# A hybrid decoder step: the sample group's value products on two column strips instead of four, with the half of each row picked on VectorE

## The chip, the cores and the metric

The kernel runs on one core of a Trainium2 chip. The metric is the device time of one execution in microseconds (us), as the median of several runs. A profile of one further execution comes with it; its times are microseconds from the first instruction of the span.

## What is computed

One step of a one-layer decoder for a prompt of 512 tokens and for eight samples of 8 new tokens each (64 rows), which share all weights. A combined input projection feeds native sparse attention (three branches: compressed blocks, selected blocks, a sliding window) and a short gated convolution; both are normed, projected, and followed by a gated feed-forward layer. Cut to what the change touches, the reference does this for the samples (8 heads, 2 key-value heads, so 4 query heads share the values of one key-value head; head size 64):

```python
s = jnp.einsum('bkgqd,bkqmd->bkgqm', qh, k_sel).astype(jnp.float32) * scale
p_slc = masked_softmax(s, (pos_sel <= q_pos[:, None])[:, :, None])
o_slc = jnp.einsum('bkgqm,bkqmd->bkgqd', p_slc.astype(v_sel.dtype), v_sel)
s = jnp.einsum('bkgqd,blkd->bkgql', qh, kw).astype(jnp.float32) * scale
...
p_win = masked_softmax(s, (dist >= 0) & (dist < WINDOW) & (kw_pos[None, :] >= 0))
o_win = jnp.einsum('bkgql,blkd->bkgqd', p_win.astype(vw.dtype), vw)
```

## The kernel before

The program is straight-line code for five engines, in an order written out by hand; semaphores pass work between them. The eight samples are handled as four pairs (gp = 0 to 3). The 128 rows of a pair are its sample (2), key-value head (2), query head of that head (4) and token (8), so rows 32j to 32j+31 belong to sample j // 2 and key-value head j % 2.

For each pair TensorE (PE) makes the scores of 2048 past keys (16 slots of 128) and of the new keys, then the scores of the 512 window keys (4 slots), turns the masked and exponentiated probabilities so that keys lie on partitions (tiles pT for the selected branch, pTw for the window, pTn for the new keys), and multiplies them with the values. This last step is values(gp), called one turn later: in its loop PE runs values(gp - 1), the compressed scores of pair gp + 1 (L2625), the window scores of pair gp (L2714), the transposes of the probabilities (L2439), two pieces of an adaLN modulation product (L2474) and the selected scores of pair gp + 1 (L2714 again, L2728 for the new keys). values(3) stands among the first steps of the prompt's attention (scores L2801, values L2933), its window half behind one more step of prompt scores.

In values(gp) the selected branch (x = 0) has 16 slots and the window branch (x = 1) has 4. For each slot four matmuls (L2771) take the turned probabilities of 32 rows as weights and the 64 value columns of those rows' key-value head as the streamed operand, and write 64 columns to partitions 32j to 32j+31 of one PSUM bank; four more (L2774) add the new keys. The last of them announces ("O", gp, x). [...]

VectorE waits for ("O", gp, 0) and ("O", gp, 1) in sample_heads (L1973), which scales each row by the inverse of its softmax sum (columns 116 and 117 of the tile small, made by L2035 and L2036 at the end of a loop turn) on its way to the rows buffer, and frees the bank; heads_done (L1979) then tells the SyncE queue that the rows can be stored, and the masked compressed and window scores follow (L1786, L1910). GpSimd waits for ("O", gp - 1, 0) before it gathers the next pair's values (L900, two gathers) and for ("O", gp - 1, 1) before it loads the next window values (L883). ScalarE takes the exponentials (L1234, L1239) and copies the turned probabilities out of PSUM (L1248).

Of the kernel before, what the change touches and what calls it, by code (L numbers as in the profile page):

```python
# [16 lines left out]
ALU = mybir.AluOpType  # L17
# [9 lines left out]
TS = NB * NQ  # L27
TOK = SEQ + TS
HALF = TOK // 2
HD, NH, NKV, G = 64, 8, 2, 4  # L30
# [23 lines left out]
C_ID, C_P8, C_ROPE, C_ROPEC, C_CAUS, C_CMB, C_CM01, C_NEW, C_WIN, C_OVL, C_TRI, C_ONE, C_END = np.cumsum(  # L54
    [0, 128, 8, 80, 16, 512, 124, 124, 256, 512, 32, 900, 128]).tolist()
# [51 lines left out]
def constants():  # L107

    c = np.zeros((128, C_END), np.float32)
    p = np.arange(128)  # L110
    c[:, C_ID:C_ID + 128] = np.eye(128)
    inv = np.float32(500000.0) ** (-np.arange(8, dtype=np.float32) * np.float32(2.0) / np.float32(16))

    def cs(pos):
        ang = pos.astype(np.float32)[:, None] * inv[None, :]
        return np.concatenate([np.cos(ang), np.sin(ang)], 1)

    for t in range(5):
        c[:, C_ROPE + 16 * t:C_ROPE + 16 * t + 16] = cs(t * 128 + p if t < 4 else PAST + p % NQ)
    c[:, C_ROPEC:C_ROPEC + 16] = cs(p * 16 + 31)  # L120
    c[:, C_CAUS + 384:C_CAUS + 512] = np.where(p[None, :] <= p[:, None], 0, NEG)
    n = np.arange(PNC)
    for t in range(4):
        ok = n[None, :] * 16 + 31 <= (t * 128 + p)[:, None]
        c[:, C_CMB + PNC * t:C_CMB + PNC * (t + 1)] = np.where(ok, 0, NEG)
        c[:, C_CM01 + PNC * t:C_CM01 + PNC * (t + 1)] = ok
    b2, q = p // 64, p % 8
    k = np.arange(TS)
    for gp in range(4):
        ok = (k[None, :] // 8 == (2 * gp + b2)[:, None]) & (k[None, :] % 8 <= q[:, None])  # L130
        c[:, C_NEW + 64 * gp:C_NEW + 64 * gp + 64] = np.where(ok, 0, NEG)
    i = np.arange(512)
    c[:, C_WIN:C_WIN + 512] = np.where((4 * (i % 128) + i // 128)[None, :] > q[:, None], 0, NEG)
    j = np.arange(32)
    c[:, C_OVL:C_OVL + 32] = (p[:, None] * 16 < (j[None, :] + 1) * 64) & (p[:, None] * 16 + 32 > j[None, :] * 64)
    t30 = np.arange(NC1)
    c[:, C_TRI:C_TRI + 900] = np.where(t30[None, :] < t30[:, None], -TIE, 0).reshape(1, 900)
    c[:, C_ONE:C_ONE + 128] = 1
    c[:, C_P8:C_ROPE] = (p % 8)[:, None]
    c[:, C_P8 + 1] = 4 * (p % 8) + p // 32  # L140
    return c


# [112 lines left out]
def decoder_kernel(nc, a, o):  # L256
# [4 lines left out]
    with ExitStack() as ctx:  # L261
# [19 lines left out]
        cst = sb("cst", C_END)  # L281
# [3 lines left out]
        pTn = hbuf[0:TS, 4096:4352].rearrange("p (x n) -> p x n", x=2)  # L285
# [3 lines left out]
        pj = proj[:, 0:5 * TEND].rearrange("p (t n) -> p t n", t=5)  # L289
# [70 lines left out]
        small = sb("small", 256)  # L360
# [9 lines left out]
        orow = orows[:, :].rearrange("p (g c n) -> p g c n", g=4, c=3)  # L370
# [104 lines left out]
        def ps(key):  # L475
            return bank[at[key][0]]
# [20 lines left out]
        def frees(ins, key):  # L497
            ins.then_inc(bank_free[at[key][0]], 1)
# [1011 lines left out]
        def _(dve):  # L1510
            steps = [0]

            def link(ins):

                steps[0] += 1
                ins.then_inc(dve_step, 1)
                dve.wait_ge(dve_step, steps[0])
# [322 lines left out]
            for m in range(4):  # L1840
                for h in range(2):
                    key = ("cv", 1, m, h)
# [16 lines left out]
            for m in range(4):  # L1859
                for h in range(2):  # L1860
                    key = ("cv", 2, m, h)
# [107 lines left out]
            def sample_heads(gp, x):  # L1969

                key = ("O", gp, x)
                want_filled(dve, key)
                frees(dve.tensor_scalar(orow[:, gp, 1 + x, :], ps(key)[:, 0:64], small[:, 116 + x:117 + x], None, ALU.mult), key)  # L1973

            def heads_done(gp):

# [10 lines left out]
            for gp in range(4):  # L1987
                more = gp < 3
                if gp:

                    want_filled(dve, ("PT", gp - 1, 5))
                for i in range(4):
                    scores(gp, i)
                nm = cst[:, C_NEW + 64 * gp:C_NEW + 64 * gp + 64]
                link(masked(("Sn", gp), ssb[:, 2048:2112], ps(("Sn", gp))[:, 0:64], nm, 4))
                dve.tensor_reduce(small[:, 112:113], small[:, 104:109], AX, ALU.min).then_inc(s_min, 1)
                frees(masked(("Sn", gp), wsb[:, 512:576], ps(("Sn", gp))[:, 64:128], nm, 20), ("Sn", gp))
                if gp == 0:
                    turn_window(0)
                else:  # L2000
                    if more:
                        turn_page(gp + 1, 0)
                    sample_heads(gp - 1, 0)
                    sample_heads(gp - 1, 1)
                    heads_done(gp - 1)
                if more:
                    cmp_scores(gp + 1)
                for i in range(4):
                    window_scores(gp, i)
                want_emptied(dve, ("Sn", gp))  # L2010
                want_emptied(dve, ("W", gp, 3))
                dve.tensor_reduce(small[:, 113:114], small[:, 120:125], AX, ALU.min).then_inc(s_min, 1)
                if more:
                    cmp_probs(gp + 1)
                    if gp == 0:
                        turn_page(1, 0)
                    turn_page(gp + 1, 1)
                    cmp_groups(gp + 1)
                if gp == 1:
                    norm_inverse(2)  # L2020
                    norm_apply(11)
                if not more:
                    keys_low()
                    queries_low(0)
                    cmp_masked(0)
                    cmp_shifted()
                    dve.wait_ge(bias_loaded, 64)
                    ada_rows(2)
                if more:
                    turn_window(gp + 1)  # L2030
                    cmp_importance(gp + 1)
                    cmp_rank(gp + 1)
                    cmp_select(gp + 1)
                dve.wait_ge(s_exp, 3 * gp + 3)
                link(dve.tensor_tensor(small[:, 114:115], small[:, 114:115], small[:, 119:120], ALU.add))  # L2035
                link(dve.reciprocal(small[:, 116:118], small[:, 114:116]))  # L2036


            def inverse_sums(s):
# [24 lines left out]
            for s in range(NST + 1):  # L2064
# [4 lines left out]
                if s < NST:  # L2069
                    t, _, gs = STEPS[s]  # L2070
                    w = 128 * (t + 1)
                    for k in range(NKV):
                        key = ("pS", s, k)
# [4 lines left out]
                        for j in range(len(gs)):  # L2078
                            c = column(s, k, j)
                            ins = dve.tensor_tensor_reduce(probs(s, k, j), ps(key)[:, w * j:w * j + w], cst[:, C_CAUS + 512 - w:C_CAUS + 512],  # L2080
                                                           -QS, 3e38, ALU.add, ALU.min, pmin[:, c:c + 1])
# [54 lines left out]
            key = ("oT", 4)  # L2136
# [99 lines left out]
            for n in range(2):  # L2236
                cols = slice(512 * n, 512 * n + 512)
                for t in range(6):
# [14 lines left out]
                    if t < 5:  # L2253
                        key, i, P = ("wo", n, t), 5 * n + t, TM[t]
# [13 lines left out]
                    if not n and t == 2:  # L2268
                        dve.wait_ge(wo_high, 3)
                        for k in range(4):  # L2270
                            ins = low(dve, last_lo[:, k], last_raw[:, k], last_hi[k])
# [11 lines left out]
            key = ("hT", 4, 0)  # L2283
# [76 lines left out]
            for p, (f, m) in enumerate(FAST):  # L2360
                key = ("gu", f, m)
# [73 lines left out]
        def _(pe):  # L2435
# [108 lines left out]
            for n in range(4):  # L2544
                ins = turn(ps(("pages",))[:, 8 * n:8 * n + 8], ptq[n])
# [21 lines left out]
            for k in range(8):  # L2567
                j = k // 4
# [5 lines left out]
                for t in range(5):  # L2574
                    key, cols = ("in", 0, t), slice(128 * t, 128 * t + TM[t])
# [11 lines left out]
            for n in range(1, 3):  # L2587
                w = min(512, TEND - 512 * n)
                for kh in range(2):
                    j = 2 * n + kh  # L2590
# [161 lines left out]
            def values(gp):  # L2752
                for i in range(6):
                    want_emptied(pe, ("PT", gp, i))
                for x in range(2):
                    if gp == 3 and x:
                        prompt_scores(1)
                    key = ("O", gp, x)
                    want_free(pe, key)
                    if x:  # L2760
                        pe.wait_ge(win_loaded[1], 32 * (gp + 1))
                    if x:
                        vv = [wnd[:, 1, b, :].rearrange("p (s n) -> p s n", s=4) for b in range(2)]
                        pp, ns, vc = pTw, 4, TVW
                    else:
                        vv = [cache(pe, 18 + 4 * gp + b) for b in range(2)]
                        pp, ns, vc = pT, 16, TVS
                    for s in range(ns):
                        for j in range(4):
                            r, c = slice(32 * j, 32 * j + 32), slice(64 * (j % 2), 64 * (j % 2) + 64)  # L2770
                            pe.matmul(ps(key)[r, 0:64], pp[:, s, r], vv[j // 2][:, s, c], start=s == 0, stop=False)  # L2771
                    for j in range(4):
                        r, c0 = slice(32 * j, 32 * j + 32), vc + 64 * (j % 2)
                        ins = pe.matmul(ps(key)[r, 0:64], pTn[:, x, r], pj[0:TS, 4, c0:c0 + 64], start=False, stop=True)  # L2774
                    fills(ins, key)


# [367 lines left out]
```

## Time and profile before

| | us |
|---|---|
| median of 3 runs | 907.01 |
| lowest and highest run | 903.81, 907.66 |
| span of the profiled execution | 917.5 |

| engine | busy us | share of the span |
|---|---|---|
| PE, matmuls | 851.0 | 93% |
| PE, weight loads (beside the matmuls) | 725.8 | 79% |
| VectorE (DVE) | 624.0 | 68% |
| ScalarE (ACT) | 374.3 | 41% |
| GpSimd (POOL) | 307.3 | 33% |

The profile's page gives the busy time of the engines, the queues of the DMA engines, and a chain of waits: the work that ended last, followed back step by step to what released it. "issue" in the chain or behind an arrow is time in which an engine waited for nothing that the profile shows; "remote" is a releaser that it could not name. The stage of the samples' attention with the four groups of value products lies between about 278 and 372 us.

### The profile page before, as it was taken

The page shows a single profiled execution, that of the slowest core. Times are in us where ns is not written, and L with a number is a line of the kernel's source. Part 1 is how long each engine was busy: PE and PEld are TensorE (multiplying, and loading weights), DVE is VectorE, ACT ScalarE, POOL GpSimd, SP SyncE. Part 2 cuts the span into 40 slices and gives each one's busy share as a digit, 9 for nine tenths or more (in the row PEclk, how much of TensorE's full clock was granted, in tenths as well). Part 3 has the DMA queues.
Part 4 walks back from the last instruction along what each step waited for, and adds up shares of the span by engine and source line. Part 5 has one row for each costly group of instructions (what it writes and reads, how often), then busy time and mean ns, then how long its engine had stood idle before and what let it go on. Part 6 is the DMA issues. An engine that isn't in the chain of part 4 may idle for free.

```text
span 917.5 us, 17109 instructions
## 1 busy us (share of the span) xinstructions
PE 851.0 (93%) x6685; PEld 725.8 (79%) x6685; DVE 624.0 (68%) x1220; ACT 374.3 (41%) x754; POOL 307.3 (33%) x303
## 2 busy tenths in 40 slices
PE   3499999999997789999999998999999999999998
PEld 2366778899994456776777798999999999888886
DVE  2146686388948674668485899988888888434444
ACT  1033262132135434866833664444444446323221
POOL 6456500000003311634400328766677773000000
PEclk9699999999998887999999999999999999999999
DMA  7988922237187987393102554333333324422201
GB/s 207 323 293 320 321 79 75 92 111 262 45 299 259 351 337 275 87 303 108 36 0 92 152 139 123 92 94 92 92 94 93 93 92 165 145 92 93 74 1 52
DMA packets 89167, 138.88 MB, mean 151 GB/s; under 512 B 9268, under 2 KB 59988, under 8 KB 84799
## 3 DMA queue, kind: packets, MB, share of 16 engines
q1 hardware_dynamic: 74866, 96.26, 32.6%
q0 software_dynamic: 9376, 40.31, 12.7%
q10 hardware_dynamic: 4844, 1.21, 0.6%
q8 instruction: 54, 0.88, 0.4%
q14 instruction: 27, 0.21, 0.1%
HBM read 130.58 MB, written 11.31 MB: 155 GB/s over the span
## 4 chain that ended last, share of the span: by engine, by line
PE 74%; DVE 10%; issue 8%; ACT 4%; POOL 2%; another core or an unknown queue 1%; DVEq 0%; POOLq 0%; ACTq 0%
PE bank L2445 17%; PE bank L2447 17%; PE bank L2446 16%; PE bank L2513 4%; PE bank L2439 4%; PE bank L2801 2%; PE bank L2474 2%; PE bank L2714 2%; PE bank L2933 2%; PE bank L2454 2%; PE bank L2455 2%; PE bank L2965 2%; PE bank L2771 1%; DVE ring_lo L535 1%
## 5 line engine op out<-in xcount | busy, mean ns | idle before, releaser
L2445 PE MATMUL bank<-s,ring_hi 128*128 128x288 f32 x620 | 184.1, 297 | 4.5 <-DVE ring_lo L535 4.5
L2446 PE MATMUL bank<-s,ring_lo 128*128 128x288 f32 x620 | 182.9, 295 | 0.0
L2447 PE MATMUL bank<-s,ring_hi 128*128 128x288 f32 x620 | 182.3, 294 | 0.0
L2445 PEld LDWEIGHTS bank<-s,ring_hi 128*128 128x128 f32 x620 | 116.2, 187 | 5.4 <-DVE ring_lo L535 5.3
L2447 PEld LDWEIGHTS bank<-s,ring_hi 128*128 128x128 f32 x620 | 116.8, 188 | 0.0
L2446 PEld LDWEIGHTS bank<-s,ring_lo 128*128 128x128 f32 x620 | 116.4, 188 | 0.0
L535 DVE TENSOR_TENSOR ring_lo<-mem,ring_hi 128x512 fp32r<-128x512 f32 x84 | 106.6, 1304 | 2.1 <-POOL mem L987 1.8
L535 DVE TENSOR_TENSOR dn_w<-wring,dn_w 128x2048 fp32r<-128x2048 f32 (+1 forms) x11 | 23.1, 2097 | 65.8 <-ACT dn_w L532 65.8
L2445 PE MATMUL bank<-dn_w,dn_hi 128*128 128x512 f32 x160 | 62.2, 389 | 0.0
L2446 PE MATMUL bank<-dn_w,dn_lo 128*128 128x512 f32 x160 | 62.2, 389 | 0.0
L2447 PE MATMUL bank<-dn_w,dn_hi 128*128 128x512 f32 x160 | 62.2, 389 | 0.0
L900 POOL DMA_INDIRECT arena<-in_cache_k_slc,idx x8 | 7.9, 991 | 162.0 <-PE bank L2447 152.0
L2445 PE MATMUL bank<-hhi,ws 128*128 128x288 f32 x192 | 56.8, 296 | 0.0
L2447 PE MATMUL bank<-h1hi,ws 128*128 128x288 f32 x192 | 56.6, 295 | 0.0
L2446 PE MATMUL bank<-h1hi,ws 128*128 128x288 f32 x192 | 56.5, 294 | 0.0
L532 ACT CAST dn_w<-wring 128x2048 fp32r<-128x2048 f32 (+1 forms) x11 | 19.3, 1757 | 83.0 <-PE bank L2447 83.0
L535 DVE TENSOR_TENSOR ring_lo<-wring,ring_hi 128x512 fp32r<-128x512 f32 x71 | 52.6, 746 | 0.5 <-ACT ring_hi L532 0.5
L532 ACT CAST ring_hi<-mem 128x512 fp32r<-128x512 f32 x84 | 50.0, 616 | 6.9 <-POOL mem L979 2.3
L979 POOL TENSOR_TENSOR mem<-wring 128x512 f32<-128x512 f32 x20 | 27.1, 1357 | 53.8 <-PE bank L2447 30.1
L532 ACT CAST ws<-wring 128x1024 fp32r<-128x1024 f32 (+2 forms) x18 | 21.8, 1247 | 48.4 <-PE bank L2455 27.2
L891 POOL DMA_INDIRECT arena<-in_cache_k_cmp,idq x32 | 30.6, 955 | 28.0 <-DVE uvT L1605 15.1
L532 ACT CAST ring_hi<-wring 128x512 fp32r<-128x512 f32 x71 | 39.8, 616 | 0.0
(448 smaller groups left out, 2127.4 us busy)
## 6 DMA issues: line engine op xcount, KB each, us to landing
wring<-in_w_gu SPq DMA_DIRECT2D x44, 512.0 KB
wring<-in_w_ada SPq DMA_DIRECT2D x16, 1024.0 KB
wring<-in_w_in SPq DMA_DIRECT2D x10, 1024.0 KB
wring<-in_w_down SPq DMA_DIRECT2D x10, 1024.0 KB
wring<-in_w_ada SPq DMA_DIRECT2D x16, 512.0 KB
proj<-in_x_prompt SPq DMA_DIRECT2D x4, 512.0 KB
mem<-in_state_k_win POOLq DMA_DIRECT2D x8, 256.0 KB
mem<-in_state_v_win POOLq DMA_DIRECT2D x8, 256.0 KB
```

Source lines behind the costliest of these rows:

```text
L532: return copy(dst, src)
L535: return eng.tensor_tensor(dst, src, hi.bitcast(F32), ALU.subtract)
L891: pool.indirect_dma_start(cring[:, slot_of(i), 512 * n:512 * n + 512], None, a[name].rearrange("l n (c i s) k d -> (l n c i) (s k d)", i=4 ...
L979: ins = pool.tensor_tensor(dst, block_of(f, 0), block_of(f, 1), ALU.subtract)
L2439: return pe.transpose(dst, src, ident[0:P, 0:P])
L2445: pe.matmul(dst, sh, ml, start=first and k == 0, stop=False)
L2446: pe.matmul(dst, sl, mh, start=False, stop=False)
L2447: ins = pe.matmul(dst, sh, mh, start=False, stop=last and k == len(pairs) - 1)
L2454: pe.matmul(dst, s, ml, start=first and k == 0, stop=False)
L2455: ins = pe.matmul(dst, s, mh, start=False, stop=last and k == len(pairs) - 1)
L2474: ins = pe.matmul(ps(key)[32 * j:32 * j + 32, :], cT[:, 32 * kk:32 * kk + 32], w[:, j, :], start=kk == 0, stop=kk == 7)
L2513: ins = pe.matmul(dst, w1v[:, u % 2, j].rearrange("p r h -> p (r h)"), x[:, j // 2, j % 2], start=j == 0, stop=j == 7)
```

## The change

The weights of a value product become 64 columns wide: both key-value heads of one sample, on one of two column strips of PE (partitions 0 to 63 for the first sample of the pair, 64 to 127 for the second). The streamed operand becomes the values of both key-value heads, 128 columns. Every row then has the products with both heads' values side by side in its bank; one half of them is the wanted one. VectorE picks it: two columns of constants hold 1 where a row belongs to key-value head 0 or 1 and 0 elsewhere, four columns of small (170 to 173) hold the inverse sums multiplied with them, and sample_heads scales the left half with the first and adds the right half times the second. The waits, the banks and their order, and the gathers stay as they are.

```diff
--- before.py
+++ after.py
@@ -138,6 +138,8 @@
     c[:, C_ONE:C_ONE + 128] = 1
     c[:, C_P8:C_ROPE] = (p % 8)[:, None]
     c[:, C_P8 + 1] = 4 * (p % 8) + p // 32
+    for k in range(NKV):
+        c[:, C_P8 + 2 + k] = (p // 32) % 2 == k
     return c
 
 
@@ -1970,7 +1972,9 @@
 
                 key = ("O", gp, x)
                 want_filled(dve, key)
-                frees(dve.tensor_scalar(orow[:, gp, 1 + x, :], ps(key)[:, 0:64], small[:, 116 + x:117 + x], None, ALU.mult), key)
+                dst, c = orow[:, gp, 1 + x, :], 170 + 2 * x
+                link(dve.tensor_scalar(dst, ps(key)[:, 0:64], small[:, c:c + 1], None, ALU.mult))
+                frees(dve.scalar_tensor_tensor(dst, ps(key)[:, 64:128], small[:, c + 1:c + 2], dst, ALU.mult, ALU.add), key)
 
             def heads_done(gp):
 
@@ -2034,6 +2038,9 @@
                 dve.wait_ge(s_exp, 3 * gp + 3)
                 link(dve.tensor_tensor(small[:, 114:115], small[:, 114:115], small[:, 119:120], ALU.add))
                 link(dve.reciprocal(small[:, 116:118], small[:, 114:116]))
+                link(dve.tensor_tensor(small[:, 170:174].rearrange("p (x k) -> p x k", x=2),
+                                       small[:, 116:118].unsqueeze(2).to_broadcast([128, 2, NKV]),
+                                       cst[:, C_P8 + 2:C_P8 + 4].unsqueeze(1).to_broadcast([128, 2, NKV]), ALU.mult))
 
 
             def inverse_sums(s):
@@ -2766,12 +2773,12 @@
                         vv = [cache(pe, 18 + 4 * gp + b) for b in range(2)]
                         pp, ns, vc = pT, 16, TVS
                     for s in range(ns):
-                        for j in range(4):
-                            r, c = slice(32 * j, 32 * j + 32), slice(64 * (j % 2), 64 * (j % 2) + 64)
-                            pe.matmul(ps(key)[r, 0:64], pp[:, s, r], vv[j // 2][:, s, c], start=s == 0, stop=False)
-                    for j in range(4):
-                        r, c0 = slice(32 * j, 32 * j + 32), vc + 64 * (j % 2)
-                        ins = pe.matmul(ps(key)[r, 0:64], pTn[:, x, r], pj[0:TS, 4, c0:c0 + 64], start=False, stop=True)
+                        for b in range(2):
+                            r = slice(64 * b, 64 * b + 64)
+                            pe.matmul(ps(key)[r, 0:128], pp[:, s, r], vv[b][:, s, :], start=s == 0, stop=False)
+                    for b in range(2):
+                        r = slice(64 * b, 64 * b + 64)
+                        ins = pe.matmul(ps(key)[r, 0:128], pTn[:, x, r], pj[0:TS, 4, vc:vc + 128], start=False, stop=True)
                     fills(ins, key)
```

## Rows read from the trace of the kernel before

**Rows 1.** The page: span, busy time by engine, the queue that carries instructions (packets, MB)

```profile
span 917.5 us, 17109 instructions
...
PE 851.0 (93%) x6685; PEld 725.8 (79%) x6685; DVE 624.0 (68%) x1220; ACT 374.3 (41%) x754; POOL 307.3 (33%) x303
...
q8 instruction: 54, 0.88, 0.4%
```

**Rows 2.** Chain of waits, first group: start us, length us, what, records

```profile
302.35 0.90 PE bank L2771 x50
303.25 3.63 issue
306.89 2.20 PE bank L2771 x78
309.09 0.37 PE bank L2774 x8
309.46 1.01 PE bank L2771 x32
310.47 0.27 PE bank L2774 x8
310.75 0.25 PE bank L2625
311.00 2.04 issue
```

**Rows 3.** Timeline of PE, second group: start, length, instruction, records, [idle before]

```profile
327.43 1.14 PE L2771 MATMUL bank<-arena,hbuf 128*32 128x64 f32 x62
329.42 1.19 PE L2771 MATMUL bank<-arena,hbuf 128*32 128x64 f32 x66 [0.84 <-issue]
```

**Rows 4.** Chain of waits, third group and what follows it

```profile
344.31 1.23 PE bank L2771 x75
345.55 2.09 issue
...
350.39 0.37 PE bank L2774 x8
...
353.77 2.75 PE bank L2439 x12
356.53 2.74 PE bank L2474 x16
```

**Rows 5.** Chain of waits, fourth group, selected branch

```profile
365.33 1.69 PE bank L2771 x109
367.02 0.88 issue
```

**Rows 6.** Busy time by stretch: stretch, length, PE, PEld, DVE, ACT, POOL, granted clock, DMA

```profile
307.20:310.40 3.20, 3.20 (x111) 2.69 (x101) 0.34 (x2) 0.15 (x2) 0.64 (x1) 0.50 1.02 414
348.20:358.20 10.00, 9.87 (x164) 6.09 (x160) 3.99 (x16) 2.81 (x6) 3.13 (x4) 0.50 0.68 246
358.40:372.00 13.60, 12.72 (x296) 10.73 (x289) 8.13 (x48) 9.44 (x33) 0.55 (x1) 1.00 0.52 191
```

**Rows 7.** Chain of waits: modulation product, short two-strip scores, the prompt's value products

```profile
339.23 1.85 PE bank L2474 x16
...
343.94 0.37 PE bank L2728 x4
...
455.30 1.93 PE bank L2933 x32
```

**Rows 8.** Timelines of GpSimd and VectorE behind the first group

```profile
309.76 1.00 POOL L900 DMA_INDIRECT arena<-in_cache_v_slc,idx  x1 [8.44 <-PE bank L2774]
311.07 0.97 POOL L900 DMA_INDIRECT arena<-in_cache_v_slc,idx  x1 [0.30 <-issue]
...
312.65 0.28 DVE L1973 TENSOR_SCALAR uvT<-bank,small 128x64 f32<-128x64 f32 x1 [2.84 <-remote]
```

**Rows 9.** Busy time by stretch, from behind the fourth group to the end

```profile
372.00:917.00 545.00, 532.86 (x3624) 468.30 (x3622) 397.10 (x662) 257.39 (x526) 217.19 (x197) 1.00 0.34 101
```

## The prediction

> **What bounds the kernel now.** I read the profile from the whole to the part. Busy time first: the program's span is 917.5 us and TensorE (PE) has work in 93% of it, so at first sight a change that makes PE stream more must cost time [rows 1]. But 93% is a mean over stages. The changed lines run in four short groups, one for each pair of samples, between 302 and 372 us, and there the chain of waits tells another story. In the first group PE issues 50 matmul records of the value product in 0.90 us (18 ns each), then stands still for 3.63 us with "issue" as the only reason, goes on for 3.86 us, and stands again for 2.04 us just after it has begun the next step [rows 2]. "issue" means that the profile knows of nothing that PE waits for: no semaphore, no data. The other groups show pauses of 0.84, 2.09 and 0.88 us at ever later places of the same loop [rows 3 to 5].
>
> What ends these pauses? An own queue carries instructions: 54 packets, 0.88 MB, about 16 KB each, against 6685 matmul and 6685 weight-load records, so a packet holds close to 248 of those, or 124 pairs [rows 1]. From the end of the first pause to the second PE issues 78 + 8 + 32 + 8 records and one of the next step, 127 pairs, one packet's worth (a few records are missing from any trace) [rows 2]. So I take the pauses as PE running out of instructions: it eats a packet in 4.1 us (306.89 to 311.00) and the next one is usable at 313.04, 6.15 us after the one before. In these groups the bound is therefore 127 pairs per 6.15 us, 48 ns for a pair, and not the 16 to 18 ns in which PE can execute one.
>
> The Trainium skill ("Runtime: NRT & Kernel Launch", section "Instruction fetch mechanics") says that instructions come in 16 KiB blocks of 256 and that crossing a block's boundary costs little and is mostly hidden. The trace agrees on the block's size and disagrees on the cost: 3.63 and 2.04 us at two boundaries in a row [rows 2]. By the page the pauses would have another cause and would stay; what that gives is the slower rival below.
>
> **The change part by part.** *The value products.* One matmul of the source is two records. A group issues now 2 x (16 x 4 + 4 + 4 x 4 + 4) = 176 records of 64 columns; afterwards 2 x (16 x 2 + 2 + 4 x 2 + 2) = 88 records of 128 columns on two strips. Over four groups 352 pairs go away, almost three packets of instructions. The streamed work doubles: four strips of 64 columns become two of 128. The price of the new record has a good row: the prompt's value products (L2933) have that very shape, 128x128 out of 64-column weights on two alternating strips, and 32 of them take 1.93 us, 60 ns each; groups of 16 give 64 ns, which I take, since a group of 88 is no longer. The bound above is four records of L2728, also two strips and 128 columns, in 0.37 us, 92 ns, most of it the start of a short burst [rows 7]. At 64 ns a group is 5.6 us of execution against 176 x 16 ns = 2.8 us now: 2.8 us more in each. But a packet then lasts 127 x 64 ns = 8.1 us where it holds value products alone, longer than the 6.15 us in which the next one comes. So the pauses should shrink or go. Group by group:
>
> First group. Nothing changes before it, so the packet's boundary stays at record 50 and the next packet at 306.89. The 50 records now end at 302.35 + 3.2 = 305.55; the pause is 1.3 us. The selected branch has 18 records left: done at 308.0 at full clock, 309.2 at half. Before: 309.46 [rows 2]. The window branch, 20 records, is done at 309.3 to 311.8. The next boundary is 128 pairs later, but the group has only 38 left: it moves past the four compressed scores and the window scores (64 pairs) into the transposes of the probabilities, and by then the packet of 313.04 is there. The window scores start at 309.7 to 312.2 and not at 313.5. VectorE follows: it reads the second product at 312.65, 3.2 us after the first was complete, right behind GpSimd's two gathers [rows 8], and would do so at 311.2 to 312.4. A gain of 0.5 to 2.8 us at the end of the masked window scores; 2.2 taken.
>
> Second group. It has the smallest pause, 0.84 us, and runs at the fast 17 to 18 ns before and after [rows 3]. Its selected branch now ends at 327.43 + 68 x 0.064 = 331.8, against 329.42 + 1.19 and the eight last records, about 330.8, now: 1.0 us later, and VectorE's read behind the gathers with it. Part of that is cover: PE still has the window scores and transposes to issue. Cost 0 to 1.3 us; 0.5 taken.
>
> Third group. The packet's boundary after record 75 is now reached at 344.31 + 4.8 = 349.1, later than the 347.64 at which the next packet is usable: no pause. All 88 records end at 349.9 against 350.76: 0.8 us gained for certain. What follows now runs at half clock: the granted clock is 0.50 (1.2 GHz) from 348.2 to 358.2, after the 2.09 us pause, and 1.00 (2.4 GHz) behind it [rows 6]. There the 12 transposes take 2.75 us and the 16 modulation products 2.74 us [rows 4]; 16 of the latter take 1.85 us at full clock [rows 7]. A PE without that pause may keep its full clock. Then the window scores (350.76 to 353.77) and the transposes give back up to half of their time, 1.5 and 1.4 us, and the products 0.9; ScalarE's casts and exponentials of the same stretch stand in the way of part of it, and I count 2.4 of these 3.8 at most. Gain 0.8 to 3.2; 2.5 taken, nearer the upper end, since the half clock follows the pause that goes.
>
> Fourth group. The selected branch takes 1.69 us, the pause of 0.88 and 27 more records at 18 to 31 ns now, 3.1 to 3.4 us [rows 2, 5]; afterwards 4.35 us: about 1.0 us lost, since the prompt's scores stand behind it in PE's order. The window branch is 0.4 us longer, mostly beside VectorE and ScalarE. Cost 0.5 to 1.5; 1.0 taken.
>
> *VectorE.* Each of the eight head reads becomes a scaled copy of one half and a multiply-add of the other: one more operation on 64 columns from PSUM, some 0.28 us like the present one [rows 8], with a wait of its own between the two, and one product of four columns per group, which I bound by the same 0.28. The first read of a pair lies under GpSimd's gathers; the second, about 0.3 us, stands in front of the copy that releases the rows and of the masked compressed scores. In the first three groups I have it within the sums above. In the fourth no row of mine shows what stands around the reads: 0 to 0.3; 0.2 taken. The constants cost nothing: the columns exist and are loaded anyway. The memory queues lose three instruction packets and gain nothing; GpSimd's value gathers wait for the selected branch and move with it by 1 us or less, and the next values are read more than ten microseconds after their gather [rows 3, 8].
>
> Sum: -2.2 + 0.5 - 2.5 + 1.0 + 0.2 = -3.0 us, with ends at -5.5 (-2.8 + 0 - 3.2 + 0.5 + 0) and +1.8 (-0.5 + 1.3 - 0.8 + 1.5 + 0.3). From 372 us to the end PE has work in 532.86 of 545 us, at full clock [rows 9], so I carry the difference to the end. The profiled span of 917.5 us is 10.5 us above the median of the runs, 907.0; I take the difference over as it is: 904.0 us.
>
> **The rivals.** *The clock comes back too.* If the shorter pauses spare PE the half clock in the first and the third group alike, the first gains its 2.8 and the third its 3.2, and the second little is lost: -5.5 us, 901.5. For it: the half-clock stretches in these two groups stand behind their pauses [rows 2, 4, 6]. Against: PE has other idle stretches there which the change leaves.
>
> *Absorbed.* The groups gain on PE, but VectorE's chain (second read behind the gathers, one more operation, mask, exponential) sets the pace: within 1 us of 907. For it: the 3.2 us distance behind the gathers [rows 8]; against: in the first and third group PE's pauses, not VectorE, are what the chain shows.
>
> *Slower: the pauses stay.* If they aren't a matter of supply but come with the place in the program, PE pays 88 x 64 - 176 x 16 = 2.8 us in each group with nothing in return, 11.3 us, and VectorE 0.3 us four times: 919. It decides from the point at which the pauses in the changed kernel are as long as now, some 9.5 us in all. Against it: the count of 127 pairs between two pauses, and that the place moves from group to group (50, 62, 75, 109 records in). The skill's rule of hidden boundaries would lead here.
>
> *The strips don't run side by side.* Then a record takes 2 x 64 ns, a group 11.3 us, and the four lose about 8.5 us each less the pauses of 9.5: 931. L2933 speaks against it: two alternating strips of this shape at 60 ns.
>
> The Trainium skill ("TensorEngine Tiling (Array Packing)", section "Performance Considerations") wants four column strips where the weights have 32 columns, two where they have 64. By that rule the change gives up half of PE's rate; the rows agree on execution (2.8 against 5.6 us), and the forecast lives from the rate not being the bound.
>
> **How the numbers follow.** Forecast 904.0 (own range 902 to 907): 0.55. Clock comes back, 901.5: 0.22. Absorbed, 907: 0.12. Pauses stay, 919: 0.08. Strips in turn, 931: 0.03. A measurement of this kernel tells about 0.5%, 4.5 us, from no change; that is 902.5 and 911.5. Faster takes the clock case, 0.22, and 0.09 of the forecast's lower end, 0.31; slower the last two, 0.11; same the rest, 0.58. The range of eight in ten is 900 to 909: it leaves out the two slow rivals and the tails.
>
> **What would show it.** In the changed trace: 88 records a group, 60 to 64 ns apart at full clock; a first pause of about 1.3 us at record 50, ending where it ends now; no pause between the first group and its window scores, and none inside the third; the second and fourth group about 1 us longer; granted clock of 1.00 somewhere between 348 and 358 us if the gain is the larger one. Wrong would be: pauses as long as now, records at 92 ns or more, or new pauses where the boundaries of the shifted packets now fall, which can happen anywhere behind the first group.

## The result and the profile after

The changed kernel takes 898.52 us (median of 5 runs, 894.08 to 900.07) where the kernel before takes 907.58 in the same comparison: 9.1 us less, ratio 0.990 with a 95% interval of 0.987 to 0.993. The forecast was 904.0 with a range of 900 to 909. The sign was right; the size is three times the forecast's and lies outside the range.

The page of the changed kernel, against [rows 1]: span, busy time by engine, the queue of instructions (packets, MB).

```profile
span 896.8 us, 16417 instructions
...
PE 847.1 (94%) x6333; PEld 727.6 (81%) x6333; DVE 627.0 (70%) x1232; ACT 374.5 (42%) x754; POOL 307.1 (34%) x303
...
q8 instruction: 51, 0.84, 0.4%
```

352 matmul records and three packets are gone, as counted. PE's busy time fell by 4 us although it streams twice as much in the groups: busy time counts work at half clock as well, at its longer durations.

The chain of waits through the four groups, against [rows 2 to 5]: start us, length us, what, records.

```profile
293.19 2.83 PE bank L2778 x50
296.02 0.60 issue
296.62 1.03 PE bank L2778 x14
...
298.02 1.02 PE bank L2778 x16
...
311.32 3.49 PE bank L2778 x64
...
316.77 10.54 DMA arena<-in_cache_v_slc,idx
...
327.45 3.71 PE bank L2778 x64
...
334.15 1.46 PE bank L2446 x12
...
343.53 3.64 PE bank L2778 x64
```

One pause is left, 0.60 us, at record 50 of the first group, where the forecast had put one of 1.3. A record takes 54 to 58 ns in the long runs of the selected branch and 64 in the 16 of the window branch. Before the third group stands something new: PE waits for the gather of its values (DMA). The 10.54 us in the chain run from the gather's issue to its landing; PE itself stands for 1.0 us of them.

Busy time by stretch over all four groups (stretch, length, PE, PEld, DVE, ACT, POOL, granted clock, DMA share, GB/s):

```profile
288.00:345.00 57.00, 52.70 (x924) 36.58 (x925) 44.84 (x179) 26.66 (x63) 15.28 (x20) 1.00 0.96 377
```

The granted clock is 1.00 (2.4 GHz) throughout, where [rows 6] had stretches of 0.50. The 16 DMA engines are busy for 0.96 of this time.

The two profiles can't be subtracted as they stand. The profiled execution before has a span of 917.5 us, where the slowest timed run took 909.68, and much of that surplus lies ahead of the change: its selected scores of the first pair start at 283.2 us, in a second profile of the same kernel (e4_before_again, below) at 268.9, after the change at 272.3. So I compare turns, from the first value record of a group to that of the next, and from the fourth group to the prompt's first value product (group starts from the chain, the prompt's from the timeline, us):

| | group 1 to 2 | 2 to 3 | 3 to 4 | 4 to the prompt's values | sum | from there to the end |
|---|---|---|---|---|---|---|
| before, the profile that was read | 25.1 | 16.9 | 21.0 | 16.6 | 79.6 | 535.6 |
| before, second profile | 22.0 | 18.5 | 19.2 | 16.3 | 76.0 | 535.5 |
| after | 18.1 | 16.1 | 16.1 | 17.8 | 68.1 | 535.5 |
| forecast of the difference | -2.2 | +0.5 | -2.5 | +1.2 | -3.0 | 0 |
| measured, against the second profile | -3.9 | -2.4 | -3.1 | +1.5 | -7.9 | 0 |
| measured, against the profile that was read | -7.0 | -0.8 | -4.9 | +1.2 | -11.5 | 0 |

The stretch from there to the end is the same in all three, so nothing won in the stage is lost behind it. The medians' 9.1 us lie between the two sums, and the second profile is of an execution of 903.2 us, where the medians of that kernel are 907 to 908.

### The profile page after: what moved, and what is told of

Same layout as the page of the kernel before. It is cut to its first block, busy times and chain, and to the rows that moved or that the text cites. A ratio compares the mean times of both kernels' runs of the same rounds, so it can differ in the third digit from the quotient of the medians.

```text
span 896.8 us, 16417 instructions
## 1 busy us (share of the span) xinstructions
PE 847.1 (94%) x6333; PEld 727.6 (81%) x6333; DVE 627.0 (70%) x1232; ACT 374.5 (42%) x754; POOL 307.1 (34%) x303
## 4 chain that ended last, share of the span: by engine, by line
PE 73%; DVE 9%; POOL 6%; issue 4%; DMA 4%; ACT 3%; DVEq 0%; POOLq 0%; ACTq 0%
PE bank L2452 17%; PE bank L2454 17%; PE bank L2453 17%; PE bank L2446 4%; POOL arena L893 4%; PE bank L2520 3%; PE bank L2808 2%; DMA arena<-in_cache_k_cmp,idq 2%; PE bank L2778 2%; PE bank L2940 2%; PE bank L2462 2%; PE bank L2461 2%; PE bank L2972 2%; PE bank L2481 2%; PE bank L2721 1%
## 5 line engine op out<-in xcount | busy, mean ns | idle before, releaser
L2520 PE MATMUL bank<-uvT,mem 128*128 128x256 f32 (+1 forms) x160 | 37.0, 388 | 4.6 <-DVE uvT L1607 4.6
```

The lines of the kernel that those rows point to most:

```text
L2520: ins = pe.matmul(dst, w1v[:, u % 2, j].rearrange("p r h -> p (r h)"), x[:, j // 2, j % 2], start=j == 0, stop=j == 7)
```

## The experiments

In each, "before" in a ratio is the kernel before, timed on the same chip in the same comparison.

**The kernel before once more (e4_before_again).** No edit.

> The kernel before once more, unchanged, for a second profile of it. The profiled execution of before has a span 10 us above the timed runs. If that came from its start, this profile has a span of 902 to 908 us with the same pauses of 2 to 4 us and the same half-clock stretches between 300 and 360 us; if the pauses were an accident of that one execution, they are missing here.

One execution of 903.2 us, span 901.4. Chain of waits, the records and pauses of the value products:

```profile
289.91 0.90 PE bank L2771 x50
290.81 2.49 issue
293.30 1.76 PE bank L2771 x78
295.05 0.37 PE bank L2774 x8
295.43 1.01 PE bank L2771 x32
296.44 0.37 PE bank L2774 x8
296.81 0.40 PE bank L2625
297.21 2.01 issue
...
312.92 2.32 issue
...
318.23 1.71 issue
...
331.58 2.22 issue
...
351.28 0.60 issue
```

With one of 0.44 at 337.05 that is 11.8 us of pauses. Between the first two lie 78 + 8 + 32 + 8 + 1 = 127 records, one packet of 128 pairs of weight load and matmul, short of one. The pauses begin at the records of [rows 2 to 5] (50 in the first group, 62 in the second, 75 in the third, 109 in the fourth); their lengths differ from one execution to another. The second turn has 2.32 us at record 62 and 1.71 in the window scores behind the group, where the profile that was read has 0.84 and, on PE's timeline, 0.97:

```profile
333.84 0.27 PE L2714 MATMUL bank<-arena,mem 32*32 32x128 f32 x1 [0.97 <-issue]
```

The half clock is there too, and again from 321.4 to 324.6 and from 335.1 to 341.7:

```profile
294.10:304.10 10.00, 7.99 (x166) 6.30 (x155) 4.42 (x18) 2.91 (x8) 4.15 (x5) 0.50 0.97 365
```

The traces also hold each packet's transfer. The first pause here runs from 290.81 to 293.30; in the window 290.84:291.82 the DMA view has the transfer of one packet (packets, MB, share of the engines):

```profile
q8 instruction: 1, 0.02, 6.1%
```

It lands at 291.81, and PE goes on 1.5 us later. It is so at every "issue" pause of 0.3 us or more in this stage, 49 in the fourteen profiles of this document: PE goes on 1.2 to 1.7 us after a 16 KB packet of this queue has landed. So PE waits for instructions there; that no longer rests on the count of records alone.

**The same streaming with the old number of instructions (e1_split).**

```diff
-for b in range(2):
-    pe.matmul(ps(key)[r, 0:128], pp[:, s, r], vv[b][:, s, :], start=s == 0, ...)
+for j in range(4):
+    b, k = j % 2, slice(64 * (j // 2), 64 * (j // 2) + 64)
+    pe.matmul(ps(key)[r, k], pp[:, s, r], vv[b][:, s, k], start=s == 0 and j < 2, ...)
```

> The changed kernel, but each two-strip product of 128 columns is issued as two of 64 columns: PE streams as much as in the changed kernel, on the same two strips and with the same reading on VectorE, while a group has 176 records again, as in the kernel before. Theory (instructions are the bound): a packet of instructions is eaten in about 127 x 29 ns = 3.7 us again, so pauses marked issue of 2 to 4 us come back in the first group and stretches of granted clock 0.50 follow them; the time returns to that of the kernel before or lies above it, 905 to 912 us. Rival (the gain comes from denser work on PE, which holds its clock up): about 898.5 us, no half clock behind 290 us. Rival (pauses belong to the place in the program): pauses as in the changed kernel, 898 to 900 us.

909.33 us, ratio 1.002 (0.999 to 1.005): the whole gain is gone. The pauses are back at the very records of the kernel before. The half clock is back from 309.4 to 312.8 and behind the fourth group, though not, as I had expected, behind the pauses of the first. Chain of the first and the fourth group, and the stretch behind the latter:

```profile
290.57 1.51 PE bank L2779 x50
292.07 1.93 issue
...
298.58 1.63 issue
...
347.76 3.35 PE bank L2779 x109
351.11 2.25 issue
```

```profile
353.90:363.90 10.00, 10.00 (x103) 8.93 (x100) 3.85 (x28) 3.91 (x18) 3.77 (x9) 0.50 0.01 2
```

PE streams here exactly what it streams after the change. What differs is the number of instructions (matmuls and their weight loads alike), so neither the strips nor the denser streaming is the cause.

**The same instructions with half the streaming (e2_half).** The values of key-value head 1 are left out, and VectorE reads the left half in one operation, without picking.

```diff
-pe.matmul(ps(key)[r, 0:128], pp[:, s, r], vv[b][:, s, :], start=s == 0, stop=False)
+pe.matmul(ps(key)[r, 0:64], pp[:, s, r], vv[b][:, s, 0:64], start=s == 0, stop=False)
```

> The changed kernel with two strips, but only the left 64 of the 128 value columns: the values of key-value head 1 are left out, and VectorE reads the left half in one operation, without picking. A group has 88 records, as in the changed kernel, and each streams half as much. Theory (supply of instructions): execution falls from 5.0 to about 2.6 us a group, but PE then eats a packet in less than the 6 us in which the next one comes, so part of it turns into pauses again; 892 to 898 us. Rival (streaming is what bounds the groups): the full 2.4 us in each of four groups and VectorE's 0.3 us come off, 886 to 889 us, with no pauses.

895.66 us, ratio 0.985 (0.981 to 0.989), 0.5% below the changed kernel with overlapping intervals. In its profile the four turns take 68.3 us together, against 68.1 after the change: the last three are 3.6 us shorter, and the first is 3.8 us longer. PE spends what it saves waiting for the next packet (chain, first and second group):

```profile
289.61 1.51 PE bank L2774 x50
291.12 3.48 issue
...
311.54 1.87 PE bank L2774 x64
...
315.86 1.50 issue
```

If execution were the bound, halving 88 x 57 ns would take some 2.4 us off each group, 9.6 in all. The runs show 2.9 as a middle value, not clear of the noise: execution alone is not the bound there, and a faster PE meets the supply again.

**All boundaries moved by 64 records, before (e3_before_shift) and after (e7_after_shift).**

```diff
-for i in range(16):
+for i in [*range(16), *range(16)]:
     for x in range(2):
         ins[x] = pe.matmul(ps(("peb", x))[64 * x:64 * x + 64, 0:1], ...)
```

> The kernel before with 64 more matmul records (the position rows of the compression are computed twice) at about 40 us, where PE waits for the first gathers, so that every boundary between packets of instructions lies 64 records earlier in the samples' stage; nothing else is touched. Theory (supply): the first pause no longer stands after record 50 of the first group but 64 records earlier, in the selected scores in front of it, and the next boundaries move by 64 as well; pauses of 1 to 4 us stay in the stage and the time is within 4 us of the kernel before. Rival (the pauses belong to the place in the program): the first pause stays after record 50. Rival (luck of where the boundaries fall): the pauses fall into other waits and the time drops by 5 us or more.

> The changed kernel with 64 more matmul records at about 40 us (the position rows of the compression are computed twice, as in the shifted version of the kernel before), so that all boundaries between packets of instructions lie 64 records earlier in the stage. Theory (supply is no longer the bound, wherever the boundaries fall): pauses of under 1 us in all, no half clock from the first group on, 897 to 900 us. Rival (the changed kernel is fast because its boundaries happen to fall well): pauses and half clock come back and the time is 902 us or more.

Before with the shift: 904.56 us, 0.996 (0.994 to 0.998), a small difference of 0.4%. After with the shift: 896.15 us, 0.987 (0.984 to 0.990), not to be told from the changed kernel without it. I had expected the pauses 64 records earlier. In the shifted kernel before, that of the first group stands at record 114 = 50 + 64 and that of the second at 126 = 62 + 64. Both go together: with a boundary every 128 records, the one at 50 moves 64 records ahead and leaves the group, and the next one comes in at 50 - 64 + 128 = 114. The third group shows both ends: its pause at 75 becomes one of 0.09 us at 75 - 64 = 11 and one of 2.63 us at 11 + 128 = 139.

```profile
291.11 1.79 PE bank L2771 x114
292.90 3.89 issue
...
313.51 1.92 PE bank L2771 x126
315.43 3.83 issue
```

A pause that moves with the number of records put in front belongs to the stream of instructions and not to the place in the program. The changed kernel keeps its speed under the same shift, so it owes nothing to a lucky boundary; its profile then has no "issue" pause in the value products at all. It does have half clock once, ahead of the second group, behind waits of PE that the change leaves in place:

```profile
306.00:309.40 3.40, 3.40 (x69) 1.14 (x39) 1.68 (x9) 0.00 (x0) 0.63 (x2) 0.50 1.02 417
```

**VectorE's picking left out (e6_no_pick).** Only the left half of each row is read, so key-value head 1's rows hold the other head's products, and the small product of the inverse sums is left out.

```diff
-link(dve.tensor_scalar(dst, ps(key)[:, 0:64], small[:, c:c + 1], None, ALU.mult))
-frees(dve.scalar_tensor_tensor(dst, ps(key)[:, 64:128], small[:, c + 1:c + 2], dst, ALU.mult, ALU.add), key)
+frees(dve.tensor_scalar(dst, ps(key)[:, 0:64], small[:, 116 + x:117 + x], None, ALU.mult), key)
```

> The changed kernel without VectorE's picking: it reads the left half alone, in one operation as before, so key-value head 1's rows come out wrong (they hold the other head's products), and the small product of the inverse sums is left out; PE's work is the changed kernel's. It measures what the picking costs. My sum had about 0.3 us for each second read on the path: 897.3 to 898.5 us, not to be told from the changed kernel. Rival (the picking sets the pace of the turn): 0.6 us in each of four groups and more through what waits for it, 894 to 896 us.

897.98 us, 0.989 (0.987 to 0.991) beside 0.990 for the changed kernel: no difference that can be measured. The picking costs what the sum had, 0.28 us a time plus a gap of 0.04; VectorE's timeline behind the first group of the changed kernel, against [rows 8]:

```profile
298.07 0.28 DVE L1976 TENSOR_SCALAR uvT<-bank,small 128x64 f32<-128x64 f32 x1
298.39 0.28 DVE L1977 SCALAR_TENSOR_TENSOR uvT<-bank,small,uvT 128x64 f32<-128x64 f32 x1
299.46 0.28 DVE L1976 TENSOR_SCALAR uvT<-bank,small 128x64 f32<-128x64 f32 x1 [0.79 <-PE bank L2781]
```

The second read follows PE at once; it isn't tied to the gathers.

**Only the second group (e9_only_second), and all but the fourth (e10_first_three).** The other groups keep four strips and the plain reading, by a condition on gp in values and sample_heads.

> Two strips, and VectorE's picking, in the second group alone; the first, third and fourth have the four strips of the kernel before. My sum gave this group a cost of 0.5 us (0 to 1.3), since the profile that I read shows one pause of 0.84 us in it: 907.5 to 909 us. Theory by the second profile of before, where the same group has pauses of 2.32 and 1.71 us: both go, execution grows by 2.0 us, and the transposes behind it are no longer at half clock: a gain of 2 to 3 us, 904 to 906 us.

> Two strips, and the picking, in the first three groups; the fourth has the four strips of the kernel before. My sum gave the fourth group a cost of 1.0 us (0.5 to 1.5), so this kernel should beat the changed one by about that: 897 to 898 us, with 12 to 20 ns a record and one pause of 0.6 to 2.5 us in the fourth group. Rival (the packets run short there too, and half clock follows): it is not faster than the changed kernel, 899 to 901 us.

The second group alone: 903.53 us, 0.995 (0.992 to 0.998), a gain of 2 to 7 us with 4.7 in the middle, where my sum had a cost of 0.5. Not all of it need come from that group: with 88 records fewer in it, every boundary behind it moves. In its profile, of an execution of 906.9 us, the second turn takes 15.3 us and the third 17.2, against 18.5 and 19.2 in the second profile of before, but the fourth takes 21.1 against 16.3. The first three without the fourth: 900.36 us, 0.992 (0.989 to 0.995), where my sum had promised 1.0 us less than the changed kernel; the intervals overlap too far to tell a difference of that size. With its old strips the fourth group has this in the chain, and half clock behind it:

```profile
341.08 1.80 PE bank L2782 x117
342.88 2.96 issue
...
346.62 2.75 PE bank L2821 x24
```

```profile
346.30:352.90 6.60, 6.60 (x88) 5.64 (x88) 2.43 (x20) 2.53 (x13) 1.50 (x4) 0.50 0.01 4
```

The 24 records of prompt scores take 2.75 us here and 1.49 in the changed kernel at full clock: here a pause in front charged what comes behind it. The fourth turn takes 21.3 us in this profile and 17.8 after the change, but 16.6 and 16.3 in the two profiles of before, whose pause in that group is 0.88 and 0.60 us with full clock behind it. Whether the fourth group gains or loses by the change hangs, by these profiles, on how long that pause is in an execution.

**The wait for the third group's values (e5_late_loads).**

```diff
 for gp in range(4):
+    if gp == 2:
+        cache(sp, 27)
+        for i in range(done + 8, done + 10): load(i)
+    if gp != 1:
-    for i in range(done + 6 + 2 * gp, done + 8 + 2 * gp): load(i)
+        for i in range(done + 6 + 2 * gp, done + 8 + 2 * gp): load(i)
     sp.wait_ge(o_row, gp + 1)
```

> The changed kernel, with the two 1 MB pieces of modulation weights that are loaded beside the third pair's value gathers held back until those values have landed; nothing is left out. In the profile of the changed kernel PE stands for lack of the third pair's values until 327.3 us, 10.5 us after their gather was issued, and it works on at once when they are there. Theory (the transfers have become the bound of that group): the gather lands 2 to 4 us earlier, the distance from the second to the third group falls from 16.3 to 12.5 to 14.5 us, and the time to 895 to 897 us. Rival (the landing only looks like the bound, PE's own order is): same time as the changed kernel, 898.5 us. Rival (the held-back weights are then late for their own products in the fourth turn): PE waits there instead and the time is the same or up to 2 us longer.

900.01 us, 0.992 (0.989 to 0.994): not faster than the changed kernel. In its profile the second turn fell from 16.3 to 15.1 us as meant (by the timelines), by less than expected, and PE now waits for the fourth group's gather, beside the loads that were held back:

```profile
331.86 12.87 DMA arena<-in_cache_v_slc,idx
344.86 5.18 PE bank L2783 x61
```

The wait moved to the next group and grew from 10.54 to 12.87 us from issue to landing, and from 1.0 to 2.6 us of PE standing still. With the DMA engines busy for 0.96 of this stage, holding a load back only changed who waits. This profile also has 1.83 us at record 50 of the first group, where the others of the changed kernel's instruction stream have 0.3 to 0.7: that pause too differs between executions.

**Less traffic, before (e8_before_light, e12_light_again) and after (e11_after_light).** Some 4 MB of modulation weights are left out.

```diff
+m = 16 if n == 2 and kh > 3 else w
-sp.dma_start(wring[:, ...at0:...at0 + w], a["w_ada"][0, 128 * kh:128 * kh + 128, c0:c0 + w])
+sp.dma_start(wring[:, ...at0:...at0 + m], a["w_ada"][0, 128 * kh:128 * kh + 128, c0:c0 + m])
```

> The kernel before, with the last four of the first eight modulation-weight pieces cut from 1 MB to 16 KB each (their other columns are left out, so the gates that come from them are wrong): some 4 MB less traffic beside the samples' groups, the same instructions everywhere. Theory (a packet of instructions comes late because it shares the transfers with the gathers and weights): the pauses of the first two groups shrink, 4.5 us together in the second profile of before, to 2 to 3, and the time falls by 1 to 4 us, to 904 to 907. Rival (the distance between packets is a fixed property of the instruction queue, whatever else is moved): the same pauses, and only the little that earlier values give, 907 to 908 us.

> The lighter version of the kernel before once more (the same weights left out), for a second profile: the first was of the slowest of its four executions, with pauses as long as in the kernel before. Theory (the packets come earlier with less traffic): an execution near 898.5 us has pauses shorter by 3 us or more in all than the 11.8 us in the second profile of before. Rival (the pauses do not depend on the traffic, and what it gives lies in earlier values): pauses of 11 to 12 us again.

> The changed kernel with the same 4 MB of modulation weights left out as in the lighter version of the kernel before, which took 6 to 7 us off that kernel without making its pauses shorter in its profile. Theory (the gathers' landing is what bounds the changed kernel now, in the third group): the wait for the third pair's values goes, 2 to 4 us, 894.5 to 896.5 us, less than the same cut gave before. Rival (the traffic costs time in another place, the same in both kernels): 6 to 7 us again, 891 to 893 us. Rival (transfers no longer matter): 898.5 us.

After the change the cut gives 895.96 us, 0.988 (0.983 to 0.993), and the wait for the third group's values is gone from the chain; the middle of the gain over the changed kernel is 2.6 us, within the uncertainty. Before the change it gives 901.01 us, 0.992 (0.989 to 0.995), about 6 us, and this I can't place. The pauses did not shrink as a whole (chain of its second profile, e12_light_again, of an execution of 902.6 us):

```profile
290.62 2.43 issue
...
311.42 0.88 issue
...
326.43 2.44 issue
...
331.34 0.89 issue
...
344.14 3.64 issue
```

Together they are 10.9 us, in the first profile (e8_before_light) 11.1, against 11.8 and 10.5 in the two of before. In the first two turns they are shorter, 3.9 and 5.6 us against 8.5 and 7.5; in the third and fourth longer, 7.0 and 5.5 against 3.3 and 3.0. The packets' transfers show what changed in the first two turns. From the end of a pause, when PE enters a packet, to the start of the next packet's transfer (DMA share and GB/s last; second profile of before in its first and third turn, then the lighter kernel in its first):

```profile
293.30:296.86 3.56, 3.56 (x127) 2.88 (x127) 1.73 (x2) 1.54 (x4) 1.00 (x1) 0.60 1.02 413
333.81:334.92 1.11, 1.11 (x61) 0.96 (x60) 0.00 (x0) 0.00 (x0) 0.00 (x0) 1.00 0.05 22
...
293.05:294.11 1.06, 1.06 (x64) 1.06 (x66) 1.06 (x1) 1.06 (x3) 0.00 (x0) 0.82 0.12 39
```

Over all profiles, where two boundaries with a pause follow each other, this distance is 1.05 to 1.35 us with the DMA engines at 0.05 to 0.54 of their time, 1.9 and 2.4 at 0.85, and 2.8 to 4.8 at 0.97 and more. So a packet did as a rule come later where gathers and weights filled the transfers; the share alone doesn't set it, since before the fourth group's pause, where the entry has to be found by counting records, the two profiles of before have 1.3 and 1.4 us with the engines busy. Where the lighter kernel before wins its 6 us stays open all the same: in its two profiles the first two turns take 35.5 and 35.8 us together, against 40.4 and 42.0 in the two of before, and the fourth takes 22.0 and 20.7 against 16.3 and 16.6.

## Why the prediction was off, step by step

The bound was read rightly and priced wrongly: the terms of the first three groups, -2.2 + 0.5 - 2.5 = -4.2 us, came out at -9.4 against the second profile of before and -12.7 against the one that was read.

**Right: the bound.** That PE runs out of instructions in the groups was the reading on which the forecast stood, and three runs carry it: the old number of instructions brings the old time back with the new streaming (e1_split), the pause follows the count of records when 64 are put in front (e3_before_shift), and half the streaming with the new number brings 2.9 us of the 9.6 that it would if execution were the bound (e2_half, by the middle value). The packets' transfers say the same: each of 49 pauses ends 1.2 to 1.7 us after one has landed. What the reading had wrong is the constant: "6.15 us" from one packet to the next was one distance among several, 3.7 to 6.2 us in the two profiles of before, the shorter ones where the DMA engines had less to do. The slower rival, in which the pauses stay, is out, and so are strips that take turns: 54 to 64 ns a record in runs of 16 and more, not 128. The Trainium skill's sentence that a block's boundary is mostly hidden ("Runtime: NRT & Kernel Launch", section "Instruction fetch mechanics") does not hold for such dense small matmuls: 11.8 us of pauses at seven places in one execution.

**Wrong: the second group ("It has the smallest pause, 0.84 us"; cost 0.5 taken).** This term has the wrong sign: the second turn became shorter, by 2.4 us against the second profile and 0.8 against the one that was read. The length of 0.84 came from one execution; in the second profile the same boundary and the next cost 2.32 and 1.71 us. With the change in this group alone the kernel gains 908.24 - 903.53 = 4.7 us (e9_only_second, medians of one comparison), some of it perhaps through the boundaries behind it. I had also left out a pause of 0.97 us in the profile in front of me, in the window scores of the second turn; the chain doesn't show it, since it follows VectorE there.

**Wrong: the price of execution (64 against 16 ns, 2.8 us a group).** The new record takes 57 ns, and the old records don't run at 16 ns throughout: behind the first group's pause most of 78 run at half clock, 1.76 us in the second profile, or 23 ns a record, so that the old groups take 4.4, 3.3 and 3.8 us without their pauses against 5.6, about 5.3 and 5.4 now. The cost is 1.2 to 2.0 us in each of the three, not 2.8.

**Mis-sized: the first and third group, and the clock in them.** The forecast had -2.2 and -2.5 us; the turns became shorter by 3.9 and 3.1 against the second profile, by 7.0 and 4.9 against the one that was read. I let the half clock go in parts of these groups and kept "other idle stretches" for the rest; in the profile after the change none is left between 288 and 345 us. The 12 transposes behind the third group went from 2.75 us [rows 4] to 1.46. That idle stretches can bring it all the same shows in the shifted kernel's 3.4 us (e7_after_shift). The fourth turn is 1.2 to 1.5 us longer in the profiles, as the sum had it (1.0 and 0.2); the runs without the change in that group can't tell so little (e10_first_three). "The clock comes back too", 901.5 us at 0.22, was the nearer case and still too small, since it counted nothing for the second group's pauses.

**Wrong, without effect: VectorE behind the gathers.** The 3.2 us of [rows 8] belong to that execution: there VectorE's second read comes 1.8 to 2.3 us after its product is complete in all three loop turns, released by something the profile can't name. In the second profile and after the change it follows within 0.2 us.

**Missed: the next bound.** The forecast said that the value gathers move with the group and are needed long after. With the turns shorter, the third pair's values land 10.5 us after their gather and PE stands 1.0 us for them. This took something off the gain: with 4 MB left out that wait is gone and the middle value is 2.6 us lower, which the noise doesn't allow to be told from nothing (e11_after_light).

**Mis-read: the level.** The profiled span of 917.5 us was no picture of the timed runs plus a constant. Of its 16.1 us above the second profile 13.8 lay in its first 270 us, and its four turns were 3.6 us longer.

## What to carry to other kernels

Where a chain shows "issue" inside a run of small matmuls, count records between the pauses: if the count is constant, suspect the supply of instructions, and look in the trace for the transfer of a packet that ends just before PE goes on. Here fewer and larger instructions won even at twice the streamed columns. Such a pause can be paid twice, since the work behind some of them ran at the lower clock here, so price it with what follows it. Read the length of such waits from more than one execution before giving a sign to a term of 1 us.

## What the runs showed of the hardware that I had not expected

PE, with some 127 pairs of weight load and matmul to a packet of instructions, stood 0.3 to 3.9 us at a boundary when it reached it before the next packet was usable, 1.2 to 1.7 us after landing. How soon that was hung on the other transfers: the next packet's transfer began 1.1 us after PE had entered one with the DMA engines nearly idle, and mostly 2.8 to 4.8 us after it with them busy throughout. The same boundary cost 0.84 us in one execution and 2.32 in another. With the clock at 1.00 or 0.50, some single pauses of 2 to 3 us were followed by 3 to 10 us at 0.50, also where PE had no idle time in that stretch (10.00 of 10.00 us busy in e1_split, 6.60 of 6.60 in e10_first_three); others were followed by none (2.32 us at 312.92 in e4_before_again, with the clock at 1.00 from 304.3 to 321.2).
